# Stick-breaking attention with four keys on a partition instead of two, in a two-layer encoder

## The chip, the cores and the metric

One Trainium2 chip; the program runs on 8 of its cores, each on one sequence of the batch of 8, with no exchange between cores. The metric is the device time in microseconds (us) of the slowest core. A core has TensorE (PE in the profile; its weight loads are PEld), VectorE (DVE), ScalarE (ACT), GpSimd (POOL) and SyncE (SP), which issues DMAs. Each engine works through its own list of instructions in order; waits on semaphores connect them. SBUF is the on-chip memory, PSUM the accumulators of TensorE: 8 banks of 128 partitions by 512 f32.

## The reference

x is (8, 2048, 1024). Layer 0 is a pooling mixer with projections, layer 1 the attention that this case is about; a gated embedding is added after each.

```
q, z = split(rms_norm(x) @ b_w_in); k, v = split(rms_norm(x) @ w_kv)   # 16 heads of 64, q and k rms-normed per head
logits = q.k / sqrt(64)
mask = s_idx < t_idx                                  # strictly causal
log_keep = where(mask, log_sigmoid(-logits), 0)
later = reverse_cumsum(log_keep) - log_keep           # over the keys between s and t
a = where(mask, exp(log_sigmoid(logits) + later), 0)
o = a @ v
x = x + (o * silu(z)) @ b_w_out
x = x + (p[i] @ ple_w[i]) * sigmoid(x @ ple_gate_w[i])
```

With e = exp(logit) a key's share is 1/(1+e) kept and e/(1+e) taken. So the logarithm of a product of (1+e) over a few keys, a cumulative sum of these logarithms over groups of keys, and one exponential per group give the weights of all keys of the group by multiplications.

## The kernel before, in words

All of x stays in SBUF, transposed, as f32 (xT_sb). Layer 0 runs first (about 345 us), then a head of 12 projection pieces ("takes"), then the attention loop, then the output projection (out1), the second gated embedding and the stores.

The attention loop goes over 8 pairs of heads c (`NC_`), and for each over 20 steps (qt, sk): 512 queries (`TT`) of both heads against 256 keys, from the latest keys backwards (`SEQ`, `NS` = 20, `NT` = 160). A partition holds two neighbouring keys, an even and an odd one. Of one step: `pe_qk` makes the logits of one parity for both heads in PSUM banks 0 and 1, `act_e` takes their exponential into E0 or E1 (this is twice per step); `dve_u` makes U = 1+E0, `dve_p` makes (1+E1)*U in place; `act_sp` takes the logarithm (spb, bf16); `pe_tri` adds its cumulative sum over the partitions into banks 2 and 3; `act_g` takes exp(-sum) into a buffer gb (gb, gb_y or gb_w); `dve_as` and `dve_ae` make the weights of the two keys (ab1, ab0); `pe_comp` adds what `pe_tri` left out of the sum, so that banks 2 and 3 carry the total on to the next step; `pe_av` multiplies the weights with the values into bank 4. After the last step of a query tile `dve_y1` multiplies bank 4 with silu(z).

On the diagonal the first step of a query tile covers only half of the queries (512 columns for the two heads instead of 1024), and a mask is added to the logits by a matmul with the identity.

The order is written out by hand, engine by engine, in `pe_program`, `act_program` and `dve_program`: in iteration n of the loop stand pieces of step n, n-1 and n-2. Between them lie the takes of the next pair of heads (16 for each pair; k, q and z of eight matmuls of 512 columns, v of 32 of 128 columns; `pe_fill`), their passes on ScalarE (`act_pass1` to `act_pass3`) and what VectorE does of them (`dve_take`, `dve_vo`); in the last pair out1 stands there. A take cannot be passed by what stands behind it in an engine's list.

Of the kernel before, what the change touches and what calls it, by code (L numbers as in the profile page):

```python
# [6 lines left out]
F32 = mybir.dt.float32  # L7
# [6 lines left out]
NC_ = 8  # L14
# [14 lines left out]
C_ID, C_TRI, C_COMP, C_BLK, C_OND = range(5)  # L29
C_ME, C_MO = 5 * 128, 7 * 128  # L30
NCB = 9
# [4 lines left out]


SEQ = [(qt, sk) for qt in range(NTT) for sk in range(2 * qt + 1, -1, -1)]
NS = len(SEQ)
NT = NC_ * NS  # L40

# [40 lines left out]
G_MOVE = (NC_ - 2) * NS + 14  # L82


# [3 lines left out]

O0 = 6
NO = NS + 2 - O0  # L90


def step_info(n):
    qt, sk = SEQ[n % NS]
    j = sk - 2 * qt
    return n // NS, qt, sk, j, 256 if j == 1 else 0


def halves(j):

    return {1: [(256, TT)], 0: [(0, 256), (256, TT)]}.get(j, [(0, TT)])


def fill_step(n):

    c, i = n // NS, n % NS
    if n < 0 or c >= NC_ - 1:
        return None, 0, 0
    if c == 0:

        return N0 + i, 0, 2 if TAKES[N0 + i][1] == 'v' else 1

    t = N0 + NS + (c - 1) * len(REST)
    for nm, _ in REST:
        if i < (2 if nm == 'v' else 1):
            return t, 3 * i, 1
        i -= 2 if nm == 'v' else 1
        t += 1


def v_taken(n):

    t, part, parts = fill_step(n)
    return t if t is not None and t not in act_at and part + 3 * parts == 6 else None
# [14 lines left out]
def build_program(nc):  # L139
# [7 lines left out]
    cst_d = din("cst", [128, NCB * 128], BF16)  # L147
# [12 lines left out]
    wscr = {nm: nc.dram_tensor(f"wscr_{nm}", [NC_, 128, NC_, 128], BF16, kind="Internal").ap() for nm in 'kqvz'}  # L160

# [16 lines left out]
    cstb = sb("cstb", [128, NCB * 128], BF16, at)  # L178
# [3 lines left out]
    ident, tri, comp, blk, ond = [cstb[:, i * 128:(i + 1) * 128] for i in range(5)]  # L182
    masks = [cstb[:, C_ME:C_ME + 256], cstb[:, C_MO:C_MO + 256]]
# [28 lines left out]
    at_kt = a1[0]  # L212
# [14 lines left out]
    xc = sb("xc", [128, NC_, TT], BF16, [at_wsl])  # L227

    gb_y = sb("gb_y", [128, 2, TT], F32, [at_y7])
    gb_w = sb("gb_w", [128, 2, TT], F32, [at_wsl])  # L230
    kq0 = [KT2[0], QT2[0]]

    def gbuf(n):
        if n % 2 == 0:
            return gb
        return gb_y if n < G_MOVE else gb_w

    def xap(c, tt):
        return xT[:, tt, c, :]

    rstd = [lnv[0][:], lnv[1][:], lnv[0][:], lnv[1][:], lnv[0][:], lnv[1][:], U0[:, 0, :], U0[:, 1, :]]
# [9 lines left out]
               pb=[pc[:], ab[0][:]],  # L251
               sg=[lnv[0][:], lnv[1][:]], tm=[U0[:, 0, :], U0[:, 1, :]])]
# [21 lines left out]
    v_vo = sem("v_vo")  # L274
# [4 lines left out]
    a_sp, p_cum, p_comp, a_g = sem("a_sp"), sem("p_cum"), sem("p_comp"), sem("a_g")  # L279
    v_as, v_ae = sem("v_as"), sem("v_ae")  # L280
    p_avs, p_ave, v_y = sem("p_avs"), sem("p_ave"), sem("v_y")
# [13 lines left out]
    def sp_program():  # L295
# [24 lines left out]
        for c, nm in LOADS:  # L320
            e.wait_ge(p_f, ready(c - 1, nm))
            e.dma_start(out=wsl[nm][:], in_=wscr[nm][c]).then_inc(d_ws[nm], 16)
# [4 lines left out]
        e.wait_ge(d_out, 16 * 32)  # L327


    def pool_program():  # L330
# [33 lines left out]

        e.wait_ge(p_f, len(TAKES))
        e.dma_start(out=Wout1, in_=bwout_d).then_inc(d_wout1, 16)  # L366
        e.dma_start(out=Wgate1, in_=gate_d[1]).then_inc(d_wgate1, 16)
        e.wait_ge(p_ave, (NC_ - 1) * NS)
        e.dma_start(out=Wple1, in_=plew_d[1]).then_inc(d_wple1, 16)
        pool_pload(e, 1, 0)  # L370
        e.wait_ge(p_ave, NT)
        pool_pload(e, 1, 1)
        for tt in range(NTT):
            for n in range(NC_):
                pool_add(e, 1, tt, n)
# [25 lines left out]
    def pe_program():  # L401
# [71 lines left out]
        e.wait_ge(a_g, NT)  # L473
# [82 lines left out]
    def pe_take(e, t, part):  # L556
# [671 lines left out]
```

## Time and profile before

| what | value |
|---|---|
| median of 3 runs | 1195.1 us (1193.87 to 1197.27) |
| profiled execution, slowest core (core 4): span from first to last instruction | 1194.8 us |
| the same span on the other cores | 1185.9 to 1192.4 us |
| PE busy | 1054.0 us, 88% |
| DVE busy | 939.5 us, 79% |
| ACT busy | 872.9 us, 73% |
| POOL busy | 179.5 us, 15% |
| granted TensorE clock, mean | 0.985 |

The profile gives the span of the profiled execution and no other time of it; the time of a run is taken around the whole program, and the median of the three runs stands 0.3 us above that span. The page cuts the span in 40 slices of 30 us. Between slices 12 and 36 both DVE and ACT show 9 tenths throughout; this is the attention loop, and it holds 740 of the 1195 us. The busy shares over the whole span are averages over stages with different limits. A busy time of the profile counts an instruction to its end, though the next one can start before that, so engines at 95% can be full.

### The profile page before, as it was taken

Reading aid. Unit: us, or ns where it says so; the run is one execution under the profiler, and the core shown is the slowest. Engines: PE = TensorE matmul, PEld = TensorE weight load, DVE = VectorE, ACT = ScalarE, POOL = GpSimd, SP = SyncE. Lnnn points to the kernel's source line nnn. Section 1 sums busy time; section 2 is a strip of 40 time slices with the busy share of each in tenths; the row PEclk is TensorE's granted clock in tenths of the full one; section 3 lists DMA queues with packets and bytes.
Section 4 is the critical chain, followed back from the end, with each engine's and each line's share of the span. In section 5 each row is a group of like instructions: output and inputs, shape, how many; then the busy total and the mean of one; then the engine's idle time right before and its main releaser. Section 6 shows DMA issues by size and latency. Waiting matters only on the chain.

```text
span 1194.8 us, 21855 instructions; the slowest of 8 cores (1185.9 to 1194.8 us)
## 1 busy us (share of the span) xinstructions
PE 1054.0 (88%) x5781; PEld 439.3 (37%) x5888; DVE 939.5 (79%) x1212; ACT 872.9 (73%) x1211; POOL 179.5 (15%) x224
## 2 busy tenths in 40 slices
PE   4879999998989988889889889889889887999997
PEld 1324434443444323333333333333333332333443
DVE  3666877433559999999999999999999999896332
ACT  2343322357659999999999999999999998895222
POOL 2004555376400000000000000000000000002335
PEclk9989999999989999999999999999999998899999
DMA  8996666741000010000000000000000006301223
GB/s 158 206 241 155 157 158 154 176 109 18 1 28 1 19 27 10 2 20 18 1 19 18 2 19 10 10 18 10 10 19 10 2 1 106 63 1 45 75 76 115
DMA packets 67334, 68.36 MB, mean 57 GB/s; under 512 B 38672, under 2 KB 55056, under 8 KB 66320
## 3 DMA queue, kind: packets, MB, share of 16 engines
q1 hardware_dynamic: 63040, 44.06, 14.1%
q0 software_dynamic: 3744, 22.55, 10.1%
q8 instruction: 54, 0.88, 0.3%
q14 instruction: 64, 0.52, 0.2%
q10 hardware_dynamic: 432, 0.35, 0.1%
HBM read 66.41 MB, written 16.78 MB: 70 GB/s over the span
## 4 chain that ended last, share of the span: by engine, by line
PE 56%; ACT 18%; issue 13%; DVE 7%; DMA 4%; POOL 1%; ACTq 1%; DVEq 0%; another core or an unknown queue 0%; SPq 0%; POOLq 0%
PE ps L552 8%; ACT E L872 8%; PE ps L506 8%; PE ps L581 7%; PE ps L630 6%; PE ps L647 5%; PE ps L672 5%; ACT spb L883 3%; PE ps L532 3%; PE ps L616 3%; PE ps L634 3%; DMA Win<-a_w_in 3%; ACT lnv L857 2%; PE ps L549 2%; PE ps L577 2%
## 5 line engine op out<-in xcount | busy, mean ns | idle before, releaser
L872 ACT ACTIVATE E<-ps 128x1024 f32<-128x1024 f32 (+1 forms) x320 | 307.2, 960 | 24.6 <-PE ps L634 19.3
L1114 DVE SCALAR_TENSOR_TENSOR E<-E,U 128x1024 f32<-128x1024 f32 (+1 forms) x160 | 178.6, 1116 | 17.4 <-ACT E L872 4.9
L883 ACT ACTIVATE spb<-E 128x1024 bf16<-128x1024 f32 (+1 forms) x160 | 159.9, 999 | 6.5 <-DVE E L1114 5.8
L630 PE MATMUL ps<-QT,KT 64*128 64x512 bf16 (+1 forms) x640 | 119.9, 366 | 47.7 <-ACT E L872 40.9
L506 PE MATMUL ps<-xh,Win 128*128 128x512 bf16 x502 | 121.7, 395 | 13.5 <-DVE xh L988 9.4
L672 PE MATMUL ps<-ab,Vt 128*64 128x512 bf16 (+1 forms) x704 | 124.3, 365 | 1.0 <-DVE ab L1130 0.7
L647 PE MATMUL ps<-spb,cstb 128*128 128x256 bf16 (+1 forms) x377 | 87.5, 326 | 29.8 <-ACT spb L883 20.3
L1108 DVE TENSOR_SCALAR U<-E 128x1024 f32<-128x1024 f32 (+1 forms) x160 | 101.3, 633 | 2.8 <-ACT E L872 2.8
L366 POOL DMA_DIRECT2D xh<-b_w_out x1 | 0.6, 570 | 676.0 <-PE ps L581 676.0
L389 POOL TENSOR_SCALAR wsb<-wst,vecs_sb 128x256 bf16<-128x256 f32 x128 | 79.8, 627 | 138.9 <-DMA wst<-w_kv 102.8
L1124 DVE SCALAR_TENSOR_TENSOR ab<-E,gb_y 128x1024 bf16<-128x1024 f32 x67 | 82.0, 1224 | 9.1 <-ACT gb_y L898 6.0
L630 PEld LDWEIGHTS ps<-QT,KT 64*128 64x128 bf16 x640 | 35.9, 93 | 138.0 <-issue 132.9
L577 PE MATMUL ps<-wsl_v,xh 128*128 128x128 bf16 x1024 | 83.6, 220 | 1.2 <-ACT lnv L851 1.2
L1124 DVE SCALAR_TENSOR_TENSOR ab<-E,gb 128x1024 bf16<-128x1024 f32 (+1 forms) x80 | 80.5, 1007 | 5.2 <-ACT gb L898 2.9
L506 PEld LDWEIGHTS ps<-xh,Win 128*128 128x128 bf16 x512 | 51.1, 100 | 82.7 <-issue 27.9
L1130 DVE TENSOR_TENSOR ab<-E,gb_y 128x1024 bf16<-128x1024 f32 x67 | 81.5, 1216 | 0.0
L1130 DVE TENSOR_TENSOR ab<-E,gb 128x1024 bf16<-128x1024 f32 (+1 forms) x80 | 80.2, 1002 | 0.0
L785 ACT ACTIVATE ubuf<-ps 128x512 f32<-128x512 f32 x32 | 19.1, 597 | 79.8 <-PE ps L506 63.2
L898 ACT ACTIVATE gb_y<-ps 128x1024 f32<-128x1024 f32 x67 | 69.9, 1043 | 7.5 <-PE ps L647 5.9
L577 PEld LDWEIGHTS ps<-wsl_v,xh 128*128 128x128 bf16 x1024 | 64.4, 98 | 26.9 <-issue 17.0
L655 PE MATMUL ps<-spb,cstb 128*128 128x512 bf16 (+1 forms) x249 | 68.6, 355 | 3.6 <-ACT gb_y L898 2.1
L581 PE MATMUL ps<-xh,wsl_k 128*128 128x512 bf16 x240 | 67.7, 386 | 4.3 <-DVE QT L1101 2.3
(102 smaller groups left out, 1741.2 us busy)
## 6 DMA issues: line engine op xcount, KB each, us to landing
wst<-w_kv SPq DMA_DIRECT2D x64, 128.0 KB, 3.7
wst<-b_w_in SPq DMA_DIRECT2D x64, 128.0 KB, 3.2
outT<-xT_sb SPq DMA_DIRECT2D x32, 256.0 KB, 2.5
xT_sb<-xT POOLq DMA_DIRECT2D x3, 2048.0 KB, 53.7
Win<-a_w_in POOLq DMA_DIRECT2D x8, 512.0 KB, 20.2
xT_sb<-xT SPq DMA_DIRECT2D x4, 512.0 KB, 9.9
Wout<-a_w_out POOLq DMA_DIRECT2D x1, 2048.0 KB, 47.4
Wgate<-ple_gate_w POOLq DMA_DIRECT2D x1, 2048.0 KB, 76.2
```

The costliest lines, as they stand in the source:

```text
L506: ins = e.matmul(ps[:, k % 4, :], Win[:, c, kc, z, :], xh[:, kc, :], start=(kc == 0), stop=(kc == NC_ - 1))
L577: ins = e.matmul(ps[:, b, bk * 128:(bk + 1) * 128], xh1[:, kc, v_keys(4 * tt + bk)], wsl['v'][:, kc, :], start=(kc == 0), stop=(kc == NC_ ...
L581: ins = e.matmul(ps[:, b, :], wsl[nm][:, kc, :], xh1[:, kc, tt * TT:(tt + 1) * TT], start=(kc == 0), stop=(kc == NC_ - 1))
L630: ins = e.matmul(ps[:, h, lo:TT], KT2[c % 2][p0:p0 + 64, sk * 256 + par:sk * 256 + 256:2], QT2[c % 2][p0:p0 + 64, qt * TT + lo:(qt + 1) * ...
L647: ins = e.matmul(ps[:, 2 + h, a:b], tri, spb[n % 2][:, h, a:b], start=(j == 1), stop=True, skip_group_check=True)
L672: ins = e.matmul(ps[p0:p0 + 64, 4, a:b], Vt2[c % 2][:, 2 * sk + par, p0:p0 + 64], ab[par][:, h, a:b], start=(j == 1 and par == 1), stop=(s ...
L872: e.activation(out=dst[:, :, lo:TT], in_=ps[:, 0:2, lo:TT], func=AF.Exp).then_inc(a_e, 1)
L883: e.activation(out=spb[n % 2][:, :, lo:TT], in_=E1[n % 2][:, :, lo:TT], func=AF.Ln).then_inc(a_sp, 1)
L1108: e.tensor_scalar(U0[:, :, lo:TT], E0[n % 3][:, :, lo:TT], 1.0, 1.0, ALU.add, ALU.mult).then_inc(v_u, 1)
L1114: e.scalar_tensor_tensor(E1[n % 2][:, :, lo:TT], E1[n % 2][:, :, lo:TT], 1.0, U0[:, :, lo:TT], ALU.add, ALU.mult).then_inc(v_p, 1)
L1124: e.scalar_tensor_tensor(ab[1][:, :, lo:TT], E1[n % 2][:, :, lo:TT], -1.0, gbuf(n)[:, :, lo:TT], ALU.add, ALU.mult).then_inc(v_as, 1)
L1130: e.tensor_tensor(ab[0][:, :, lo:TT], E0[n % 3][:, :, lo:TT], gbuf(n)[:, :, lo:TT], ALU.mult).then_inc(v_ae, 1)
```

## The change

A step now covers 512 queries against 512 keys, four keys to a partition (`SEQ` has 10 entries, `NT` = 80). Four logits and exponentials are made (W0, and three slots of Wa or Wb); `dve_u` adds 1 to W0 in place, `dve_p` runs three times (k = 1, 2, 3) and leaves the products of two, three and four keys; one logarithm, one cumulative sum and one exponential `act_g` serve all four. The weights of keys 1 to 3 are products with gb (`dve_s`: key 1 by itself, keys 2 and 3 in one instruction of 2048 elements). The weight of key 0 is made on ScalarE: `pe_l0` makes the logits of key 0 a second time and adds them into banks 2 and 3, and `act_w0` takes the exponential. For this the constants of the sums are negated. `pe_carry` then takes these logits out again (with KN2, a negated copy of the keys that `pool_kn` makes) and adds the rest of the sum.

On the diagonal one step covers the 512 keys of its 512 queries: the upper half of the queries on 128 partitions, and of the lower half both heads share 256 columns, one on partitions 0 to 63 and one on 64 to 127, so the width is 768 (`WD`). Values on the other half of the partitions come from VA2, a copy that a DMA makes (`sp_va`).

The value takes now make three differences and one plain row: `act_vc` copies three blocks from PSUM on ScalarE, `dve_take` subtracts, `pool_v3` copies the fourth. The new buffers Wb and gb lie where the last 10 of the 32 tiles of x were; these are written to a DRAM buffer xscr before the loop and read back after it. The takes are cut into 60 places for each pair of heads (7 in a full step, 5 or 4 in a diagonal one).

```
-SEQ = [(qt, sk) for qt in range(NTT) for sk in range(2 * qt + 1, -1, -1)]
+SEQ = [(qt, kb) for qt in range(NTT) for kb in range(qt, -1, -1)]
+WD, WF = 768, 1024
+def step_slots(n):
+    if not diag:
+        return (0, 1, 2, 3, 4, 5, 6)
+    return (0, 1, 2, 4, 5) if qt % 2 == 0 else (0, 1, 3, 5)
...
 (pe_program, iteration n)
+            pe_place(e, n, 0)
             if n < NT:
                 pe_qk(e, n, 1)
             if 1 <= n <= NT:
                 pe_tri(e, n - 1)
+            pe_place(e, n, 1)
+            if n < NT:
+                pe_qk(e, n, 2)
             if n >= 2:
-                pe_av(e, n - 2, 1)
+                pe_av23(e, n - 2)
+            pe_place(e, n, 2)
+            if 1 <= n <= NT:
+                pe_l0(e, n - 1)
+            pe_place(e, n, 3)
+            if n < NT:
+                pe_qk(e, n, 3)
+            pe_place(e, n, 4)
+            if 1 <= n <= NT:
+                pe_carry(e, n - 1)
+                pe_av(e, n - 1, 0)
+            pe_place(e, n, 5)
+            if 1 <= n <= NT:
+                pe_av(e, n - 1, 1)
             if n + 1 < NT:
                 pe_qk(e, n + 1, 0)
...
 (pe_logits, on the diagonal; k is one of four keys)
+            e.matmul(ps[:, bank + h, 0:256], KT[p0:p0 + 64, k0 + k:k0 + TT:4], QT[p0:p0 + 64, q0 + 256:q0 + TT], ...)   # h = 0, 1
+            e.matmul(ps[p0:p0 + 64, bank, 256:TT], KT[p0:p0 + 64, k0 + k:k0 + 256:4], QT[p0:p0 + 64, q0:q0 + 256], ...) # h = 0, 1
+        e.matmul(ps[:, bank + 1, 0:256], ident, maskt[:, 0, 3 - k:259 - k], ...)
+        return e.matmul(ps[:, bank, :], ident, maskt[:, :, 3 - k:259 - k], ...)
...
+    def pe_carry(e, n):
+        if kb == 0:
+            return
+        e.wait_ge(a_w0, n + 1)
...
+    def act_w0(e, n):
+        e.wait_ge(p_l0, n + 1)
+        e.activation(out=ab[:, 0, 0:w], in_=psf[:, 2 * TT:2 * TT + w], func=AF.Exp).then_inc(a_w0, 1)
...
 (dve_s, keys 2 and 3)
+            e.scalar_tensor_tensor(ab[:, 2:4, 0:w], Wk[n % 2][:, 1:3, 0:w], -1.0,
+                                   gb[n % 2][:, 0:w].unsqueeze(1).broadcast_to([128, 2, w]), ALU.add, ALU.mult).then_inc(v_s2, 1)
...
 (sp_program)
+        e.wait_ge(g_xadd, 32)
+        e.dma_start(out=xscr, in_=x_end).then_inc(d_xs, 16)
...
+        e.wait_ge(v_s2, NT)
+        e.dma_start(out=x_end, in_=xscr).then_inc(d_xr, 16)
```

TensorE's list in the middle of a pair of heads, before: two steps away from the diagonal. L630 are the logits, L647 the sum (`pe_tri`), L655 its rest (`pe_comp`), L672 the products with the values, L581 a take of z.

```order
362 L655 MATMUL ps<-spb1_100,cstb_47 128x512 x2
363 L581 MATMUL ps<-xh1_88,wsl_z_87 128x512 x2
364 L630 MATMUL ps<-QT0_91,KT0_89 128x512 x2
365 L581 MATMUL ps<-xh1_88,wsl_z_87 128x512 x3
366 L647 MATMUL ps<-spb0_99,cstb_47 128x512 x2
367 L672 MATMUL ps<-ab1_98,Vt0_93 64x512 x2
368 L630 MATMUL ps<-QT0_91,KT0_89 128x512 x2
369 L672 MATMUL ps<-ab0_97,Vt0_93 64x512 x2
370 L581 MATMUL ps<-xh1_88,wsl_z_87 128x512 x3
```

The same place after the change, one full step of 512 keys and the start of the next. L686 are logits (also those of key 0 for `pe_l0`), L722 the sum, L746 the negated keys and L749 the rest of the sum (`pe_carry`), L776 the products with the values (x4: keys 2 and 3 of the step two back).

```order
449 L686 MATMUL ps<-QT0_88,KT0_86 128x512 x2
450 L722 MATMUL ps<-spb0_94,cstb_47 128x512 x2
451 L637 MATMUL ps<-xh1_85,wsl_z_84 128x512 x2
452 L686 MATMUL ps<-QT0_88,KT0_86 128x512 x2
453 L776 MATMUL ps<-ab_80,Vt0_90 64x512 x4
454 L637 MATMUL ps<-xh1_85,wsl_z_84 128x512 x3
455 L686 MATMUL ps<-QT0_88,KT0_86 128x512 x2
456 L637 MATMUL ps<-xh1_85,wsl_z_84 128x512 x3
457 L686 MATMUL ps<-QT0_88,KT0_86 128x512 x2
458 L637 MATMUL ps<-xh1_85,wsl_z_84 128x512 x2
459 L746 MATMUL ps<-QT0_88,KN0_96 128x512 x2
460 L749 MATMUL ps<-spb0_94,cstb_47 128x512 x2
```

What stood in two rounds (rest, logits, sum, values, logits, values) is now one round that is broken into more pieces: logits of key 0 and the carry stand between the products of keys 2 and 3 and the first logits of the next step.

VectorE's list before, two steps: L1108 is U, L1114 the product, L1124 and L1130 the two weights, L1101 a take of k.

```order
477 L1124 SCALAR_TENSOR_TENSOR ab1_98<-E1_1_82,gb_y_103 128x1024
478 L1101 SCALAR_TENSOR_TENSOR KT1_90<-ps,vecs_sb_44,lnv1_49 128x512
479 L1130 TENSOR_TENSOR ab0_97<-E0_1_79,gb_y_103 128x1024
480 L1108 TENSOR_SCALAR U0_83<-E0_0_78 128x1024
481 L1114 SCALAR_TENSOR_TENSOR E1_1_82<-E1_1_82,U0_83 128x1024
482 L1124 SCALAR_TENSOR_TENSOR ab1_98<-E1_0_81,gb_96 128x1024
```

After: one full step. L1251 is 1+W0, L1278 the weights of keys 2 and 3 of the step two back, L1262 the three products, L1273 the weight of key 1 of the step before, L1229 and L1239 takes of v and z.

```order
530 L1251 TENSOR_SCALAR W0_78<-W0_78 128x1024
531 L1278 SCALAR_TENSOR_TENSOR ab_80<-Wb_100,gb1_102 128x2048
532 L1229 TENSOR_TENSOR Vt0_90<-ps,vtmp_93 128x384
533 L1262 SCALAR_TENSOR_TENSOR Wb_100<-Wb_100,W0_78 128x1024
534 L1273 SCALAR_TENSOR_TENSOR ab_80<-Wa_79,gb0_101 128x1024
535 L1262 SCALAR_TENSOR_TENSOR Wb_100<-Wb_100 128x1024 x2
```

The instruction of 2048 elements stands directly behind the one that waits for the first exponential of the current step, and it belongs to a step two back.

## Rows read from the trace of the kernel before

**Rows 1.** The page: busy time and share of the span, by engine.

```profile
PE 1054.0 (88%) x5781; PEld 439.3 (37%) x5888; DVE 939.5 (79%) x1212; ACT 872.9 (73%) x1211; POOL 179.5 (15%) x224
```

**Rows 2.** Stretches: from:to and length, busy us per engine, clock, DMA share, GB/s.

```profile
546.10:637.60 91.50, 80.67 (x505) 32.98 (x514) 87.83 (x105) 87.35 (x117) 0.00 (x0) 1.00 0.05 13
1003.10:1089.90 86.80, 78.23 (x374) 26.12 (x380) 81.86 (x96) 71.25 (x83) 0.55 (x2) 0.92 0.25 45
```

**Rows 3.** Timeline (start, us): first logits; last y1 of three pairs.

```profile
349.27 0.29 PE L630 MATMUL ps<-QT,KT 64*128 64x256 bf16 x2 [1.79 <-DVE QT L1101]
...
546.11 0.68 DVE L1137 TENSOR_TENSOR y<-ps,y 128x512 bf16<-128x512 f32 x1
...
637.65 0.68 DVE L1137 TENSOR_TENSOR y<-ps,y 128x512 bf16<-128x512 f32 x1
...
1089.86 0.69 DVE L1137 TENSOR_TENSOR y<-ps,y 128x512 bf16<-128x512 f32 x1
```

**Rows 4.** Timeline of DVE in the last pair of heads.

```profile
1071.62 0.68 DVE L1108 TENSOR_SCALAR U<-E 128x1024 f32<-128x1024 f32 x1
1072.22 0.68 DVE L1142 TENSOR_TENSOR xT_sb<-ps,xT_sb 128x512 f32<-128x512 f32 x1
1072.82 1.21 DVE L1114 SCALAR_TENSOR_TENSOR E<-E,U 128x1024 f32<-128x1024 f32 x1
1073.95 1.22 DVE L1124 SCALAR_TENSOR_TENSOR ab<-E,gb 128x1024 bf16<-128x1024 f32 x1
1075.09 1.22 DVE L1130 TENSOR_TENSOR ab<-E,gb 128x1024 bf16<-128x1024 f32 x1
```

**Rows 5.** Timeline of ACT in the same place.

```profile
1070.66 1.02 ACT L872 ACTIVATE E<-ps 128x1024 f32<-128x1024 f32 x1
1071.58 0.62 ACT L812 ACTIVATE QT<-xT_sb 128x512 bf16<-128x512 f32 x1
1072.10 1.02 ACT L898 ACTIVATE gb<-ps 128x1024 f32<-128x1024 f32 x1
1073.00 1.03 ACT L872 ACTIVATE E<-ps 128x1024 f32<-128x1024 f32 x1
```

**Rows 6.** Timeline of PE: small tiles in pairs, then full ones.

```profile
708.45 0.41 PE L672 MATMUL ps<-ab,Vt 128*64 128x512 bf16 x2
708.79 0.39 PE L630 MATMUL ps<-QT,KT 64*128 64x512 bf16 x2
...
709.45 0.51 PE L577 MATMUL ps<-wsl_v,xh 128*128 128x128 bf16 x6
709.90 0.59 PE L655 MATMUL ps<-spb,cstb 128*128 128x512 bf16 x2
710.33 0.38 PE L581 MATMUL ps<-xh,wsl_z 128*128 128x512 bf16 x1
```

**Rows 7.** Timeline: how one engine follows another, where it waits.

```profile
705.62 1.11 ACT L872 ACTIVATE E<-ps 128x1024 f32<-128x1024 f32 x1
...
706.88 0.39 PE L630 MATMUL ps<-QT,KT 64*128 64x512 bf16 x2 [0.56 <-ACT E L872]
...
1082.04 1.21 DVE L1114 SCALAR_TENSOR_TENSOR E<-E,U 128x1024 f32<-128x1024 f32 x1
...
1083.40 1.06 ACT L883 ACTIVATE spb<-E 128x1024 bf16<-128x1024 f32 x1 [1.30 <-DVE E L1114]
...
1084.70 0.59 PE L647 MATMUL ps<-spb,cstb 128*128 128x512 bf16 x2 [0.80 <-ACT spb L883]
...
1085.50 1.03 ACT L898 ACTIVATE gb_w<-ps 128x1024 f32<-128x1024 f32 x1 [1.05 <-PE ps L647]
...
1086.77 1.23 DVE L1124 SCALAR_TENSOR_TENSOR ab<-E,gb_w 128x1024 bf16<-128x1024 f32 x1 [0.65 <-ACT gb_w L898]
...
1088.14 0.41 PE L672 MATMUL ps<-ab,Vt 128*64 128x512 bf16 x2 [0.23 <-DVE ab L1124]
```

**Rows 8.** DMA issues: KB each, median us from issue to landing.

```profile
xh<-b_w_out POOLq DMA_DIRECT2D x1, 2048.0 KB, 16.5
```

More of the change, by code:

```diff
@@ L273, in build_program @@
     g_w = sem("g_w")
-    v_vo = sem("v_vo")
+    d_xs, d_xr = sem("d_xs"), sem("d_xr")
+    d_va = [sem(f"d_va{i}") for i in range(2)]
+    a_vc, g_v3, g_kn = sem("a_vc"), sem("g_v3"), sem("g_kn")
     p_f, v_f = sem("p_f"), sem("v_f")
@@ L363, in pool_program @@
                 pool_pload(e, 0, tt + 2)
+        for t in range(len(TAKES)):
+            if t in K_AT:
+                pool_kn(e, t)
+            if t in V_AT:
+                pool_v3(e, t)
         e.wait_ge(p_f, len(TAKES))
@@ L619, in pe_out1, with pe_logits @@
             ins.then_inc(p_o1, 1)
-    def pe_qk(e, n, par):
-        c, qt, sk, j, lo = step_info(n)
-        if 2 * n + par >= 1:
-            e.wait_ge(a_e, 2 * n + par)
-        if n % NS == 0 and par == 0:
-            e.wait_ge(v_f, max(ready(c, 'k'), ready(c, 'q')))
+    def pe_logits(e, n, k, bank, start):
+        c, qt, kb, diag, w = step_info(n)
+        KT, QT, k0, q0 = KT2[c % 2], QT2[c % 2], kb * TT, qt * TT
+        if not diag:
+            for h in range(2):
+                p0 = 64 * h
+                ins = e.matmul(ps[:, bank + h, :], KT[p0:p0 + 64, k0 + k:k0 + TT:4], QT[p0:p0 + 64, q0:q0 + TT],
+                               start=start, stop=True, skip_group_check=True)
+            return ins
@@ new lines, in pe_logits, with pe_qk @@
+        for h in range(2):
+            p0 = 64 * h
+            e.matmul(ps[p0:p0 + 64, bank, 256:TT], KT[p0:p0 + 64, k0 + k:k0 + 256:4], QT[p0:p0 + 64, q0:q0 + 256],
+                     start=False, stop=False, skip_group_check=True)
+        e.matmul(ps[:, bank + 1, 0:256], ident, maskt[:, 0, 3 - k:259 - k], start=False, stop=True, skip_group_check=True)
+        return e.matmul(ps[:, bank, :], ident, maskt[:, :, 3 - k:259 - k], start=False, stop=True, skip_group_check=True)
+    def pe_qk(e, n, k):
+        c = n // NS
+        if n + k >= 1:
+            e.wait_ge(a_e, 4 * n + k)
+        if n % NS == 0 and k == 0:
+            e.wait_ge(v_f, max(ready(c, 'k'), ready(c, 'q')))
+        pe_logits(e, n, k, 0, True).then_inc(p_qk, 1)
@@ L670, in pe_av, with pe_av23, pe_weighted @@
+    def pe_av23(e, n):
+        e.wait_ge(v_s2, n + 1)
+        pe_weighted(e, n, 2)
+        pe_weighted(e, n, 3).then_inc(p_av2, 1)
+    def pe_weighted(e, n, k):
+        c, qt, kb, diag, w = step_info(n)
+        V, VA, end = Vt2[c % 2], VA2[c % 2], kb == 0 and k == 3
+        if not diag:
             for h in range(2):
                 p0 = 64 * h
-                ins = e.matmul(ps[p0:p0 + 64, 4, a:b], Vt2[c % 2][:, 2 * sk + par, p0:p0 + 64], ab[par][:, h, a:b],
-                               start=(j == 1 and par == 1), stop=(sk == 0 and par == 0))
@@ L674, in pe_av @@
-        ins.then_inc(p_avs if par == 1 else p_ave, 1)
+                ins = e.matmul(ps[p0:p0 + 64, 4, :], V[:, 4 * kb + k, p0:p0 + 64], ab[:, k, h * TT:(h + 1) * TT],
+                               start=False, stop=end, skip_group_check=True)
+            return ins
+        for h in range(2):
+            p0, b0 = 64 * h, h * TT
+            e.matmul(ps[p0:p0 + 64, 4, 256:TT], V[:, 4 * kb + k, p0:p0 + 64], ab[:, k, b0:b0 + 256],
+                     start=(k == 0), stop=end, skip_group_check=True)
```

535 lines of the change are left out of this document (309 added, 226 removed).

## The prediction

> **What bounds the kernel now.** I read the page's busy times first [rows 1]: PE leads with 88%, but that is a mean over stages. The stretches are the second view: in one pair of heads (the first of [rows 2]) DVE is busy 87.8 us of 91.5 and ACT 87.4, PE 80.7. The timeline gives the period: the last y1 of two pairs stand at 546.11 and 637.65, 91.5 us apart, and the loop runs from 349.27 to 1089.86 [rows 3], 740.6 us. So all that the change can move lies there.
>
> The third view is the timeline without waits, because a busy time runs to an instruction's end while the next one starts earlier. On DVE a three-operand instruction of 1024 elements holds the engine 1.14 us (1072.82 to 1073.95 to 1075.09), U 0.60, one of 512 elements 0.60 [rows 4]. On ACT 1024 elements hold 0.92 and 512 hold 0.52 [rows 5]. The three DVE instructions of 1.14, U and one out1 of 0.60 make 4.62 us, and this stretch does repeat without a wait: there DVE is the bound. On PE two full matmuls of 512 columns hold 0.43 us (709.90 to 710.33), so 512 columns are 0.215. Two small tiles (64*128 or 128*64) run beside each other: a pair lasts 0.39 to 0.41 in all, and the next pair of another shape starts 0.34 after it, 0.215 of streaming and 0.12 for the change of shape [rows 6].
>
> With these the engines' loads for one pair of heads before are: DVE 16 full steps x 4.02 + 4 half steps x 2.15 + takes 13 = 86; ACT 16 x 3.7 + 4 x 1.95 + 18 for the passes = 85; PE 147,456 columns (a pair of small tiles counted once) x 0.42 ns = 61.5 and 128 changes of shape x 0.12 = 15, together 76.5. DVE and ACT bound it, with 5 to 6 us of waits.
>
> **What the change does to the loads.** Width in full is 1024, on the diagonal 768 (held 0.70 on ACT and 0.87 on DVE, between the 512 and the 1024).
> ACT: 7 instead of 8 exponentials and logarithms for 512 keys: 6 x 7 x 0.92 + 4 x 7 x 0.70 = 58 instead of 67, plus 1.5 for four copies of v of 384 elements: 85 becomes 77.5.
> DVE: one U instead of two for 512 keys, the other six products stay: 6 x (0.60 + 6 x 1.1) + 4 x 5.6 = 66 instead of 73, and the takes of v fall from 2.7 to 1.9: 86 becomes 79.
> PE: the program's list gives 147,968 columns, as good as before (the logarithm's sum is halved, the second logits of key 0, their removal and five instead of four sets of masks eat it), but 184 changes of shape instead of 128: 61.7 + 22 = 83.5 instead of 76.5.
> By loads alone PE is the new bound, below DVE's old 86. The question is the chain.
>
> The Trainium skill, "TensorEngine Tiling (Array Packing)", under Restrictions and Gotchas (Gotcha 1), says that different row tiles can't access one PSUM bank at the same time. It speaks against the new 64x64 pairs on the diagonal, which write one bank from two row tiles. No row here shows such a pair; the value products in [rows 6] share a bank and do run together, but they are column tiles. What it would cost is a rival below.
>
> **The chain of a full step.** Handing over costs, from the ends and starts in [rows 7]: exponential to logits 0.15, logarithm to its sum 0.24, PE to ACT 0.21, ACT to DVE 0.24, DVE to PE 0.14, DVE to ACT 0.15. Put the first exponential e0(n) at 0. It ends at 1.02; U starts at 1.26, and behind it in DVE's list stands the weights instruction of keys 2 and 3 of step n-2, at 1.86. No row has 2048 elements; 512 last 0.68 and 1024 last 1.22 [rows 4], so two ends: 2.29 by that slope, 2.44 as two instructions; below, 1.3 if the broadcast operand came free. I take 2.29: ends 4.15. PE's list has these products (av23) behind the third logits, so they start at 4.29, and everything behind waits: 0.43 + 0.12, then a place of a take. Sixteen takes of 4096 columns in 60 places are 1092 columns, 0.46 us, + 0.12: 5.42. Second logits of key 0, 0.39: 5.81. ACT's w0 6.02 to 7.04. The carry 7.19: negated keys 0.34, the rest 0.43 + 0.12, products of key 0 0.34, place 0.58, products of key 1 0.34: 9.33. First logits of step n+1 0.39 and 0.21: the next e0 stands at 9.93. So 9.9 us, where the loads ask 7.4 of DVE and 6.4 of ACT (takes apart). The other strands end earlier: the third product of DVE at about 9.4 is needed at 10.8; ACT has about 1 us free before w0 and 2 behind e3, which holds the passes.
>
> **A diagonal step.** One set of logits is a pair of 256 columns, a 64x64 pair of 256 and 768 columns of masks: 0.23 + 0.23 + 0.32, and 0.17 to the end, 0.95 instead of 0.39. e0 0.80, logits at 0.95 to 1.90, e1 2.11 to 2.91, logits to 4.0, av23 to 4.5, place to 5.1, logits of key 0 5.5, w0 5.7 to 6.7; no carry, since the step before was a last one; products, place, products, first logits, hand over: 8.7. The step before it carries 0.56 more for the first logits on the diagonal.
>
> **Sum for a pair of heads:** 6 x 9.9 = 59.4; 4 x 8.7 = 34.8; 4 x 0.56 = 2.2; takes of DVE that fall between U and the weights, two of q, k, z and two of v, 1.4: 97.8 against 91.5, so +6.3. The last pair took 86.8 (the second of [rows 2]), as out1 gives ACT and DVE less to do; the chain doesn't care: its first 14 places are empty, 14 x 0.3 on the chain's share, 96, so +9. Seven times 6.3 and 9: +53.
>
> Beside the loop: 2.6 MB of x are written at its head and read at its end. 2 MB took 16.5 us [rows 8], so about 21 each; the write starts when the last add of layer 0 is done, some 25 us before the first gb; the read has about 30 us until the add of tile 22. I take 0, at worst 10. The copies of v on ACT add about 1 us in the head. POOL's 64 small copies and the small DMAs of values fall in an empty engine and queue; a take's values are read at least a dozen places later. 1194.8 + 53 gives 1248; the median stands 0.3 above the span, which I leave out.
>
> **Rivals.**
> (a) The engines' loads decide, as before: the longest, PE's 83.5, and the same 5.8 us of waits make 89.3 instead of 91.5, 2.2 x 7 and about 4 in the last pair: 1175. For it: before, DVE ran without waits in the last pair, though it too was tied in a chain of logits, logarithm and sum. Against: a step of one round leaves nothing to do beside the first logits when they are late, and the order fixes it.
> (b) The chain holds but is shorter than I add up, 9.2 for a full step (for instance the weights instruction 1.6 us, or hand-overs hidden by PE's early weight loads): then 93.5 to 91, 1190 to 1205.
> (c) The 64x64 pairs serialize: 0.11 each, 9 pairs a diagonal step of which 6 lie on the chain, 32 steps: +21, 1268.
> (d) The transfer of x isn't hidden at the loop's head or end: +10 on top of any, 1258.
> The other side of my forecast is (a); it decides from the point where a full step takes under 9.2.
>
> **Chances.** Forecast 0.57 (its own range 1222 to 1263), (a) 0.18, (b) 0.12, half of it within 0.3% or faster, (c) 0.08, (d) 0.05. About 0.3% is what a measurement of this kernel can tell from no change (1191.5 to 1198.7). Faster: (a) 0.18 and 0.03 of (b); same: 0.04; slower: 0.75. The range from 1188 to 1268 leaves out most of (a) and the upper tail.
>
> **What would show it.** After: y1 to y1 of the last tile about 98 us a pair; DVE busy under 86% and ACT under 84% of it, with DVE's waits in front of U (on the exponential of key 0, about 1.9 us a step) and PE's in front of av23 (on DVE's weights) and of the carry (on ACT's w0); ACT's waits in front of w0 and of the first exponential. The weights instruction of 2048 elements at 2.3 us. Logits on the diagonal 0.95 us to the end. Wrong it would be if DVE or PE ran without waits in the loop, if PE did not wait for the weights at av23, or if a full step took under 9.2.

## The result, and the profile after

The changed kernel takes 1360.4 us (median of 4 runs, 1359.37 to 1409.98), the kernel before 1195.75 beside it: ratio 1.1376, 95% interval 1.1357 to 1.1395. It is slower, as forecast, but by 165 us where 53 were forecast, and it lies outside the range of 1188 to 1268. In some runs the cores of one die show a lower clock and the time is longer (1409.98 us is such a run, and the ratio leaves it out), so below the fastest run is given where a kernel was run more than once.

The page after, busy time per engine and the two rows of the 40 slices (34 us each) that matter, PE's busy tenths and the clock that TensorE was granted. The first answers to [rows 1].

```profile
PE 1150.8 (85%) x6368; PEld 479.2 (35%) x6368; DVE 890.3 (66%) x1020; ACT 847.0 (62%) x1163; POOL 225.4 (17%) x288
...
PE   5789999988788888888888888888888888887997
...
PEclk9889999999999998998999999999789888798999
```

DVE fell from 939.5 to 890.3 us and ACT from 872.9 to 847.0, though the kernel got longer. The loads went the way that the change sends them, and no engine is busy all of the span. In one pair of heads DVE's busy time fell by 6.1 us (87.83 in the first of [rows 2], 81.76 in the fourth row below; 7 were forecast), ACT's by 2.9 (87.35 to 84.50; 7.5 were forecast).

Stretches of the kernel after, one pair of heads each (the first with the fill of the pipeline, the last without takes); to be held against [rows 2]. Columns: from:to and length; busy us of PE, PEld, DVE, ACT, POOL; clock; DMA share; GB/s.

```profile
349.80:475.00 125.20, 106.01 (x677) 44.38 (x675) 89.18 (x91) 99.40 (x134) 6.96 (x9) 0.97 0.05 13
475.00:587.30 112.30, 92.81 (x576) 38.29 (x574) 81.75 (x80) 84.48 (x110) 6.37 (x8) 0.94 0.05 12
587.30:701.60 114.30, 94.25 (x574) 38.70 (x572) 81.69 (x81) 84.50 (x110) 6.10 (x8) 0.93 0.05 12
701.60:810.20 108.60, 89.16 (x574) 37.80 (x573) 81.76 (x81) 84.50 (x111) 6.65 (x8) 0.98 0.05 12
810.20:918.80 108.60, 89.03 (x576) 37.62 (x574) 81.76 (x82) 84.42 (x110) 6.65 (x8) 0.98 0.05 12
918.80:1034.70 115.90, 96.35 (x576) 39.11 (x574) 81.74 (x82) 84.70 (x110) 6.11 (x8) 0.90 0.04 11
1034.70:1151.30 116.60, 96.03 (x544) 37.09 (x542) 80.91 (x80) 82.97 (x107) 5.04 (x9) 0.86 0.13 22
1151.30:1251.00 99.70, 82.40 (x416) 27.71 (x415) 75.75 (x73) 63.89 (x76) 1.58 (x3) 0.89 0.14 28
```

Two things are to be seen. A pair takes 108.6 us at best where 91.5 stood before; DVE is busy 81.8 of 108.6. And the pairs between the first and the last with a clock below 0.98 take longer, 112 to 117, with nearly the same busy time on DVE and ACT. From 349.8 to 1251.0 the loop is 901.2 us, 740.6 before [rows 3]: 160.6 of the 163.8 us by which the spans differ.

The timeline of one full step (start, us, engine, line, what, idle time before and its releaser). It starts 1.14 us behind the start of the step's first exponential (782.88). L1044 is w0, the weight of key 0 on ScalarE.

```profile
784.02 0.69 DVE L1251 TENSOR_SCALAR W<-W 128x1024 f32<-128x1024 f32 x1 [0.45 <-ACT W L1018]
...
784.63 2.38 DVE L1278 SCALAR_TENSOR_TENSOR ab<-Wb,gb 128x2048 bf16<-128x2048 f32 x1
...
785.65 0.59 PE L722 MATMUL ps<-spb,cstb 128*128 128x512 bf16 x2 [1.18 <-ACT spb L1025]
...
787.16 0.62 PE L776 MATMUL ps<-ab,Vt 128*64 128x512 bf16 x4
...
789.03 1.02 ACT L1044 ACTIVATE ab<-ps 128x1024 bf16<-128x1024 f32 x1 [0.64 <-PE ps L686]
...
790.44 0.39 PE L746 MATMUL ps<-QT,KN 64*128 64x512 bf16 x2
```

This is the strand of the prediction: exponential, 1+W0, the weights instruction of 2048 elements, and 0.15 us behind its end the products with the values. They start 4.28 us behind the exponential (4.29 forecast), and w0 6.15 (6.02 forecast). The end of the same step:

```profile
793.34 0.38 PE L698 MATMUL ps<-cstb 128*128 128x512 bf16 x1
793.55 0.81 PE L637 MATMUL ps<-xh,wsl_z 128*128 128x512 bf16 x3
...
794.51 0.60 ACT L944 ACTIVATE lnv<-ps 128x512 f32<-128x512 f32 x1 [1.82 <-PE ps L637]
795.01 0.81 ACT L1018 ACTIVATE W<-ps 128x768 f32<-128x768 f32 x1
```

The logits of the next step are done at 793.72. ACT could take their exponential 0.2 later. But in its list the first pass of a take of z stands ahead of it, and that waits 1.82 us for the matmuls of z, which TensorE makes behind the logits. The exponential starts at 795.01, 1.1 us late. From 782.88 to 795.01 this step takes 12.1 us. The forecast for it was 9.9 and 0.56 for the larger first logits of the diagonal step that follows. Two things came on top. Behind the products TensorE doesn't wait for w0: that ends at 790.05, but a place stands ahead of the negated keys (L746, 790.44), and its own list is the chain. A place of three matmuls takes 0.75 with the change of shape where 0.58 were counted, and the first logits of the next step stand at 9.84 us instead of 9.33. The other 1.1 us are the pass.

### The profile page after: what moved, and what is told of

It reads as the page before. It is cut to its first block, busy times and chain, and to the rows that moved or that the text cites. A ratio compares the mean times of both kernels' runs of the same rounds, so it can differ in the third digit from the quotient of the medians.

```text
span 1358.6 us, 22416 instructions; the slowest of 8 cores (1347.2 to 1358.6 us)
## 1 busy us (share of the span) xinstructions
PE 1150.8 (85%) x6368; PEld 479.2 (35%) x6368; DVE 890.3 (66%) x1020; ACT 847.0 (62%) x1163; POOL 225.4 (17%) x288
## 4 chain that ended last, share of the span: by engine, by line
PE 63%; DVE 12%; ACT 11%; issue 8%; DMA 3%; POOL 1%; ACTq 1%; DVEq 0%; SPq 0%; POOLq 0%
PE ps L637 10%; PE ps L608 7%; DVE ab L1278 7%; PE ps L562 7%; PE ps L776 4%; PE ps L686 4%; ACT W L1018 4%; PE ps L675 4%; PE ps L633 3%; PE ps L588 3%; PE ps L695 3%; DMA Win<-a_w_in 2%; PE ps L691 2%; PE ps L698 2%; PE ps L781 2%
## 5 line engine op out<-in xcount | busy, mean ns | idle before, releaser
L1018 ACT ACTIVATE Wa<-ps 128x1024 f32<-128x1024 f32 (+1 forms) x120 | 112.5, 938 | 34.1 <-PE ps L698 20.0
L1018 ACT ACTIVATE Wb<-ps 128x1024 f32<-128x1024 f32 (+1 forms) x120 | 112.4, 937 | 24.1 <-DVE ab L1278 12.6
L686 PE MATMUL ps<-QT,KT 64*128 64x512 bf16 x480 | 102.8, 420 | 28.8 <-ACT W L1018 25.1
L1251 DVE TENSOR_SCALAR W<-W 128x1024 f32<-128x1024 f32 (+1 forms) x80 | 51.2, 640 | 96.8 <-ACT W L1018 96.3
L1262 DVE SCALAR_TENSOR_TENSOR Wa<-Wa 128x1024 f32<-128x1024 f32 (+1 forms) x80 | 89.1, 1114 | 28.4 <-ACT Wa L1018 28.0
L1044 ACT ACTIVATE ab<-ps 128x1024 bf16<-128x1024 f32 (+1 forms) x80 | 75.2, 940 | 42.9 <-PE ps L686 22.2
L1262 DVE SCALAR_TENSOR_TENSOR Wb<-Wb 128x1024 f32<-128x1024 f32 (+1 forms) x80 | 89.1, 1114 | 17.8 <-ACT Wb L1018 16.9
L776 PE MATMUL ps<-ab,Vt 128*64 128x512 bf16 x384 | 76.2, 437 | 24.2 <-DVE ab L1278 22.7
L418 POOL TENSOR_SCALAR KN<-KT 128x128 bf16<-128x128 bf16 x32 | 33.4, 1045 | 349.8 <-DVE KT L1246 192.3
L1278 DVE SCALAR_TENSOR_TENSOR ab<-Wa,gb 128x2048 bf16<-128x2048 f32 (+1 forms) x40 | 83.4, 2086 | 0.0
L1278 DVE SCALAR_TENSOR_TENSOR ab<-Wb,gb 128x2048 bf16<-128x2048 f32 (+1 forms) x40 | 83.4, 2084 | 0.0
L637 PE MATMUL ps<-xh,wsl_q 128*128 128x512 bf16 x256 | 77.4, 414 | 0.1
```

What stands on the lines that cost most here:

```text
L637: ins = e.matmul(ps[:, b, :], wsl[nm][:, kc, :], xh1[:, kc, tt * TT:(tt + 1) * TT], start=(kc == 0), stop=(kc == NC_ - 1))
L686: ins = e.matmul(ps[:, bank + h, :], KT[p0:p0 + 64, k0 + k:k0 + TT:4], QT[p0:p0 + 64, q0:q0 + TT], start=start, stop=True, skip_group_chec ...
L776: ins = e.matmul(ps[p0:p0 + 64, 4, :], V[:, 4 * kb + k, p0:p0 + 64], ab[:, k, h * TT:(h + 1) * TT], start=False, stop=end, skip_group_chec ...
L1018: e.activation(out=dst, in_=psf[:, 0:w], func=AF.Exp).then_inc(a_e, 1)
L1044: e.activation(out=ab[:, 0, 0:w], in_=psf[:, 2 * TT:2 * TT + w], func=AF.Exp).then_inc(a_w0, 1)
L1262: e.scalar_tensor_tensor(W[:, k - 1, 0:w], W[:, k - 1, 0:w], 1.0, W0[:, 0:w] if k == 1 else W[:, k - 2, 0:w], ALU.add, ALU.mult).then_inc( ...
```

## The experiments

Each is the changed kernel with one edit unless said otherwise. The pair times are from y1 to y1 of the last query tile, as in the stretches above.

**The bare chain.** All takes out of the loop.

```
-TAKES = [(0, nm, t) for nm, t in FIRST] + LOOP0 + [(c, nm, t) for c in range(2, NC_) for nm, t in REST]
+TAKES = [(0, nm, t) for nm, t in FIRST]
-FILLS += [[(_t, _p)] for _p in range(6 if TAKES[_t][1] == 'v' else 3)]
...
```

> The changed kernel without the takes of the loop: all eight pairs of heads use the keys, queries and values of the first pair, y1 is multiplied with a query buffer instead of silu(z), out1 stays in the last pair. What is left is the bare chain. Theory A (the chain as added up in the prediction is right, and what came on top is the takes: engines that wait in their lists for a piece of a take): a full step 8.5 us, a diagonal one 7.6, a pair of heads about 84 instead of 109 to 116, the whole about 1170. Theory B (the chain itself was added up too short, each hand-over or instruction longer than the rows of before gave): a pair at 92 or more, the whole at 1230 or more.

Measured: 1314.1 us, pairs of 102.5 to 105.0. Not the 84 of theory A, and by its numbers theory B, but the clock went away, so this is no reading of it. One pair:

```profile
587.70:691.30 103.60, 78.85 (x342) 22.26 (x340) 71.60 (x64) 63.29 (x70) 0.00 (x0) 0.60 0.00 1
```

The granted clock is 0.60, so TensorE stood at the lower of its levels (1.2 GHz) for most of it. The run can't tell the theories apart. It shows something else, which the next one completes.

**The takes on TensorE alone.** Their matmuls stay; passes, VectorE's share and sums of squares go.

```
-take_done = {i: t for t, i in done_at.items()}
+take_done = {}
...
```

> As the one before, but TensorE makes the matmuls of all takes at their places; their passes on ScalarE, their share of VectorE, GpSimd and the sums of squares on TensorE are left out. Theory A (waits for passes): the pair comes to the 97.8 us that the prediction's chain gave, the whole to about 1270. Theory C (the matmuls themselves in front of the chain's pieces cost it, at the clock that is granted): a pair 105 or more, the whole above 1320.

Measured: 1265.6 us. Six pairs take 97.9, 97.8, 100.5, 98.5, 97.8 and 100.9 us. The first row is one of them; the second is the same view of the kernel before with the same parts left out, which comes further down.

```profile
563.40:661.20 97.80, 85.55 (x566) 36.48 (x564) 71.10 (x64) 63.45 (x71) 0.00 (x0) 1.00 0.04 12
```

```profile
520.00:601.00 81.00, 76.05 (x494) 32.26 (x501) 77.48 (x85) 71.95 (x81) 0.00 (x0) 1.00 0.05 14
```

Theory A: the prediction's 97.8 us a pair are nearly what the chain takes with the matmuls of the takes and nothing else of them. About a thousand and six hundred matmuls more than the bare chain, and 49 us less, because the clock is 1.00 instead of 0.60.

**A pass behind the first exponential.**

```
-            act_place(e, n, 0)
             if n < NT:
                 act_e(e, n, 0)
+            if n:
+                act_place(e, n - 1, 6)
+            act_place(e, n, 0)
             act_place(e, n, 1)
```

> ScalarE's share of places 6 and 0 moved behind the first exponential of the step. Theory A: a pass that waits for the matmuls of place 6 (up to 1.8 us) no longer holds the first exponential up: 2 to 4 us a pair, the whole 1330 to 1345. Rival: these waits were beside the chain, under 5 us in all, 1355 to 1362.

Measured: a median of 1451.7 us in three runs. In each of them only four cores have a clock like that of the changed kernel (0.94 to 0.96), and their spans are 1378.7 to 1392.5 us, against 1341.3 to 1360.0. By these it is about 30 us slower where 15 to 30 faster were expected, a miss of both theories. The wait of 1.82 us in the timeline is real, but the pass is needed as well, and behind the exponential it stands ahead of the logarithm: on core 0, in the third pair of each kernel, TensorE waits 9.9 us for the logarithm ahead of the full sums (L722) instead of 6.1.

**The weights of keys 2 and 3 first.**

```
+            if n >= 2:
+                dve_s(e, n - 2, 2)
             dve_place(e, n, 0)
             if n < NT:
                 dve_u(e, n)
             dve_place(e, n, 1)
-            if n >= 2:
-                dve_s(e, n - 2, 2)
```

> VectorE's list with the weights of keys 2 and 3 (of step n-2) ahead of 1+W0 of step n. If the strand first exponential, 1+W0, weights, products of keys 2 and 3 is on the chain in the full steps: 0.7 to 1 us a full step, 35 to 50 us in all, about 1315. Rival: another strand (logarithm, sum, logits of key 0) is as long, under 10 us in all.

Measured: 1319.7 us, pairs of 105.7 to 106.5 (one of 109.5). 41 us less, as expected: the strand over the weights was on the chain. The clock is steadier too, 0.97 in five pairs running, so a part of the gain may be the clock's.

**The passes' work without their waits**, added to the kernel of 1265.6 us.

```
+            e.activation(out=sqk[:], in_=xap(0, 0), func=AF.Square).then_inc(w_a, 1)       # first pass, at its place
...
+            e.activation(out=lnv[0][:], in_=xap(0, 0), func=AF.Square).then_inc(w_a, 1)    # second and third
...
+            e.activation(out=lnv[1][:], in_=xap(0, 0), func=AF.Square).then_inc(w_a, 1)
...
+            e.tensor_tensor(QT2[0][:, 0:TT], xap(0, 0), xap(1, 0), ALU.mult).then_inc(w_v, 1)   # VectorE's share
```

> As the kernel with the takes on TensorE alone (1265.6 us, 97.8 a pair), and in addition the passes of ScalarE, VectorE's share of the takes and the sums of squares on TensorE at their places and in their sizes, but on data that no other engine writes, so that they wait for nobody. If the 11 us a pair that came on top are waits between the engines that the passes bring: 98 to 101 a pair, the whole 1268 to 1290. If it is the time of the passes themselves (24 us a pair on ScalarE, 10 on VectorE): 106 or more, the whole above 1325.

Measured: 1316.5 us, pairs of 105.1 to 107.6. Neither expectation: it lies between the two, nearer to the second. So 51 of the 95 us between 1265.6 and 1360.4 come with the work itself, at places where it was counted as hidden (the clock is a little lower with it, 0.95 to 0.98 a pair against 0.94 to 1.00). The other 44 are what the hand-overs of the passes between the engines bring, and the clock.

**ScalarE's passes alone**, the rest of that work left out.

> As the kernel with the passes' work and no waits (1316.5 us), but ScalarE's passes alone; VectorE's share of the takes and the sums of squares on TensorE are left out. Between the kernels with the matmuls alone (1265.6) and with all work (1316.5) lie 51 us. If it is ScalarE's time in front of the chain's pieces: 1300 or more. If VectorE's: under 1285. Halves would mean that they add up.

Measured: 1302.0 us, but on core 1 alone, which had a clock of 0.962; the others have spans of 1283.2 to 1294.5. By the slowest core that is 36 us of the 51, by the median of the eight spans 27 of 50 (1262.1, 1289.1 and 1311.7 us). So ScalarE has a half of them or more, and VectorE's share and the sums of squares have the rest: the two add up.

**VectorE's share of a take one place later** (`take_done.get(s - 5)` for `s - 4`).

> VectorE's share of a take of k, q or z one place later (five behind the matmuls instead of four). VectorE waited for the third pass 5 to 6 us a pair. If that holds the chain up: 2 to 4 us a pair less, the whole about 1335 to 1345. If it lies beside the chain, or comes back as a wait of TensorE for the bank: 1355 or more.

Measured: 1365.5 us, spans of 1358.1 to 1364.3. Nothing gained. In two pairs VectorE's waits for the third pass of k and q fell from 11.1 to 2.8 us, and its waits for the first exponential rose from 22.9 to 33.1: the former lay beside the chain.

**Passes moved behind the third exponential and behind w0.**

```
...
             if n < NT:
                 act_e(e, n, 2)
-            act_place(e, n, 3)
+            act_place(e, n, 1)
             if 1 <= n <= NT:
                 act_w0(e, n - 1)
-            act_place(e, n, 4)
+            act_place(e, n, 2)
+            act_place(e, n, 3)
...
```

Place 4 goes behind the fourth exponential with this.

> The changed kernel with ScalarE's share of the takes moved out of the places ahead of the logarithm and ahead of gb: place 1 stands behind the third exponential, places 2 and 3 behind w0. If a pass in front of the logarithm or of gb puts the strand logarithm, sum, gb, logits of key 0, w0 off: 3 to 5 us a pair less, the whole 1320 to 1340. Rival: the passes come later, the bank of a take is free later, and TensorE waits there: no gain or slower, as when places 6 and 0 were moved behind the first exponential.

Measured: 1424.0 us, pairs of 119.5 to 123.2, 64 us slower, as the rival has it. The clock is lower too (0.90 in the pairs of 123). Whom TensorE waits for now, in 220 us of it, and below that in the same stretch of the changed kernel (columns: us in total, times, longest):

```profile
PE ps L650 <- ACT sqk L947: 14.1, 10, 2.1
PE ps L776 <- DVE ab L1277: 6.0, 8, 1.2
```

```profile
PE ps L722 <- ACT spb L1025: 12.0, 8, 1.9
PE ps L691 <- ACT W L1018: 7.3, 6, 1.7
PE ps L686 <- ACT W L1018: 6.3, 9, 0.9
PE ps L776 <- DVE ab L1278: 5.9, 7, 1.2
```

The new one, 14.1 us, is the matmul for the sum of squares (L650), which stands in TensorE's list at its place and waits for the first pass; everything of the chain that is behind it waits too. In the changed kernel the same matmul waits 0.4 us in all. A pass that ScalarE makes later holds TensorE, one that it makes earlier holds ScalarE. The passes are a second chain through the same lists.

**Both orders together**, passes moved and weights first.

> Passes moved, and the weights of keys 2 and 3 first on VectorE (that alone 1319.7 us). If the two strands are separate, the gains add up: 1285 to 1300. If one of them covers the other: 1315 or more. Faster than before the change (1196) by neither theory.

Measured: 1383.0 us. The expectation counted on a gain from the moved passes, and by themselves they lose 64 us. Against that kernel it is 41 less, the same 41 that the weights gave by themselves: the two moves add up, but one of them is a loss.

**Products of keys 2 and 3 behind the second logits of key 0**, on top of the weights first.

```
+            pe_place(e, n, 2)
+            if 1 <= n <= NT:
+                pe_l0(e, n - 1)
             if n >= 2:
                 pe_av23(e, n - 2)
```

> The weights of keys 2 and 3 first on VectorE, as before (1319.7 us), and on TensorE the products with them behind the second logits of key 0 instead of ahead of them. By the chain ScalarE's exponential for key 0 starts 0.5 us earlier in each step and the products lie beside it: about 4 us a pair, the whole 1285 to 1300. Rival: the strand over the logarithm bounds now, 1315 or more.

Measured: 1332.8 us, 13 more than without. With the weights first, the products no longer wait for VectorE in either kernel. The second logits of key 0, now ahead of them, wait for gb instead, 5.5 us in two pairs where there was no such wait: they are added into the banks that `act_g` reads. Still, the pairs at a clock of 1.00 take 105.6 and 105.9 us, as much as those without the move at 0.97. The loss stands in others, above all at 0.95 and 0.88 (109.0 and 112.5 us), and how it splits was not tested. A miss for the chain as I drew it; the number lies in the rival's range, and TensorE's wait for the logarithm is as long as without the move (12.3 against 12.0 us in two pairs), so the trace does not bear it out.

**No second logits of key 0.**

```
-            if 1 <= n <= NT:
-                pe_l0(e, n - 1)
 (act_w0)
-        e.wait_ge(p_l0, n + 1)
+        e.wait_ge(p_cum, n + 1)
 (pe_carry)
-            e.matmul(ps[:, 2 + h, :], KN2[c % 2][p0:p0 + 64, kb * 128:(kb + 1) * 128], QT2[c % 2][p0:p0 + 64, qt * TT:(qt + 1) * TT],
...
```

> The changed kernel without the second logits of key 0 and without their removal by the negated keys (the weight of key 0 lacks its logit then): w0 on ScalarE follows gb without going over TensorE. By the chain 0.39 and 0.21 us a step for the logits and the hand-over, 0.34 for the negated keys in a full step, 0.76 for the logits in a step behind a diagonal one: 8 us a pair, the whole about 1300. If the granted clock falls with the work that is left out, less than half of it.

Measured: 1304.5 us, at a mean clock of 0.955 to 0.974 (0.947 to 0.957 in the changed kernel). 56 us, as expected from the chain: this is what the detour of the first key's weight over TensorE to ScalarE costs. By pair it is about 7 us, about what the whole change was meant to take off ACT (7.5 us a pair).

**No masks on the diagonal.**

> The five pairs of mask matmuls of each diagonal step left out (the causal mask is not applied inside the 512 by 512 blocks on the diagonal). They are 768 columns, 0.32 us each, 6.4 us a pair of heads. If all lie on the chain: 40 to 50 us less in all, 1310 to 1320. If the diagonal steps wait elsewhere: under 15 us. A third outcome: TensorE has less to do, its granted clock falls and the gain is lost.

Measured: 1347.5 us, 13 us less, at a mean clock of 0.912 to 0.926 instead of 0.947 to 0.957. The third outcome: pairs at 109.2 to 116.0, with a clock of 0.82 to 0.90 in them. What the masks would bring at an even clock isn't shown.

**Zero matmuls where TensorE waits for the logarithm.**

```
+            if 2 <= n < NT:
+                for i in range(3):
+                    e.matmul(ps[:, 2 + i % 2, :], ones_h0[64:128, :], QT2[(n // NS) % 2][64:128, 0:TT], start=False, ...)
```

> The changed kernel with three more matmuls of 512 columns a step, zero weights, added to the sums right behind the logits of key 1, where TensorE waits for the logarithm (0.4 to 1.9 us). They change no value. If the dips of the granted clock cost what the stretches say, 4 us a pair and more in the first: the clock stays at 0.98 and above, pairs at 108 to 110, the whole 1325 to 1340. If the clock is not helped or costs nothing: 1360 or more, as 0.64 us of work a step were added.

Measured: 1347.1 us, 13 less although 0.64 us of TensorE's time were added to each of 78 steps. The same pairs as the second and the sixth above:

```profile
475.90:587.10 111.20, 97.11 (x606) 39.88 (x604) 81.93 (x82) 84.84 (x111) 6.67 (x8) 0.97 0.05 12
917.20:1027.60 110.40, 95.68 (x606) 39.64 (x604) 81.70 (x81) 84.78 (x110) 6.66 (x8) 0.98 0.05 12
```

0.97 and 0.98 instead of 0.94 and 0.90, 111.2 and 110.4 us instead of 112.3 and 115.9. The clock is a part of the loss, but the pairs that had 0.98 already became 1.2 and 2.7 us longer with the added work.

**The same with the weights first.**

> The same with the weights of keys 2 and 3 first on VectorE (alone 1319.7 us, pairs at 106 with a clock of 0.97). The waits of TensorE are shorter there. If the clock is the rest: 1300 to 1315. If not: 1325 or more.

Measured: 1326.1 us, 6 more than without the zero matmuls. Its pairs stand at 0.96 to 0.98, hardly above those without, so the matmuls win nothing back there and cost their time.

**The kernel before without its passes**, as the run of 1265.6 us is of the changed one.

```
 (before.py, pe_program, act_program, dve_program)
-            if t in stat_at:
-                pe_stat(e, t)
...
-            t_done, _, _ = fill_step(n - 2)
-            t, _, _ = fill_step(n - 1)
+            t_done = t = None
```

> The kernel before, with the matmuls of the takes in the loop and without their passes on ScalarE, their share on VectorE and the sums of squares; all pairs of heads use the keys, queries and values of the first, y1 is multiplied with a query buffer. VectorE bounds it; 11 us of takes a pair go from it, 18 us of passes from ScalarE. If the kernel before pays the passes as engine time: 80 to 83 us a pair instead of 91.5, the whole about 1120, a fall as large as the changed kernel's (111 to 98). If it hid them: above 1165.

Measured: 1118.4 us, pairs of 80.8 to 81.5 instead of 91.5, as expected if the passes are paid as engine time. Its row is the second shown above: DVE is busy 77.5 of 81.0. The kernel before pays 77 us for the passes, 10.5 a pair, and DVE's busy time falls by 10.3. The changed kernel pays 95.

## Why the prediction was wrong in size

**Direction and cause.** The loop is tied by a chain and not by the engines' loads: so it is. DVE and ACT are busy 81.8 and 84.5 us of at least 108.6; rival (a) with its 1175 is out, and rival (b) too.

**The chain.** The prediction gave 97.8 us a pair. The kernel with the takes on TensorE alone has 97.8 or 97.9 in three of six pairs, and 98.5 to 100.9 in the others, whose clock is 0.94 to 0.98. That the figures agree to the tenth is luck: 1.4 of the 97.8 were for VectorE's share of the takes, which this kernel leaves out. Step by step they are close too. In the pair shown, from one first exponential to the next, full steps ahead of a full one take 9.4 to 10.6 us (9.9 forecast), full steps ahead of a diagonal one 10.4 to 11.0 (10.5), diagonal steps 8.0 to 9.4 (8.7 and 9.3). The weights instruction was taken at 2.29 us and lasts 2.28 in the median; the weights first brought the 41 us that this strand should bring, and the second logits of key 0 their 56. Its detailed order is less sure than its length. One of its signs did not show: TensorE waits 22.7 us in the loop for VectorE ahead of the products (L776), but for w0 ahead of the carry only once, 0.6 us. Its longest wait, 47.7 us ahead of L722, is for the logarithm, on a strand that the prediction left out of its sum. And a rearrangement worked out from it (products later) lost 13 us.

**The step that failed** is the sentence "ACT has about 1 us free before w0 and 2 behind e3, which holds the passes", and with it the term of 1.4 us for DVE's takes. I added the matmuls of the takes to the chain and gave everything else of them to idle time. 24 us of passes a pair on ACT do fit into its idle time by their sum (34 us a pair in the kernel of 1265.6). They don't fit by their place: each stands at a fixed point of a list, most of them ahead of a piece of the chain, and a take of k or q goes four times from engine to engine. Their work costs 51 us, where about 10 were in the sum. Their waits, with the dips of the clock, cost 44 more, where none were. Two pairs show where: TensorE waits 4.0 us for the logarithm (L722) without the passes and 12.0 with them.

**What this makes of the comparison.** The 91.5 us of before held its passes already, and I set them against 97.8 without them. Like with like it is 81.0 against 97.8 a pair without passes, 1118.4 against 1265.6 in all: 147 us. With them it is 1195.75 against 1360.4: 165 us. So the passes make the two kernels differ by 17 us more; the larger part of the error is that the same cost was counted on one side only.

**The clock** was no term of the prediction. Pairs at 0.98 take 108.6 us, those at 0.94 to 0.86 take 4 to 8 more; that alone does not say which is the cause. The zero matmuls change no value, lifted the clock and got 13 us back, net of their own time, which I take as a lower bound on its share.

**The last pair** measured 99.7, forecast 96, against 86.8: +13 for +9. The 96 does not come out of its own terms either: 97.8 less 14 x 0.3 is 93.6. The first pair and the tail (107.6 instead of 104.9 us) add to it: without passes the whole stands at 1265.6 where 1248 was forecast.

**Rival (c)**, that the 64x64 pairs on the diagonal run one after the other. The trace after shows one of the logits and one of the values' pairs:

```profile
702.60 0.30 PE L691 MATMUL ps<-QT,KT 64*128 64x256 bf16 x2
702.83 0.33 PE L695 MATMUL ps<-QT,KT 64*64 64x256 bf16 x2
703.09 0.28 PE L697 MATMUL ps<-cstb 128*128 128x256 bf16 x1
...
704.15 0.29 PE L783 MATMUL ps<-ab,Vt 64*64 64x256 bf16 x1
704.16 0.29 PE L784 MATMUL ps<-ab,VA 64*64 64x256 bf16 x1
```

The two value products start 0.01 us apart and write one bank on different partitions. The next shape follows 0.26 us after the start of the pair of logits, where the 64*128 pair ahead of it, which writes two banks, took 0.23: they run together, as one after the other would add 0.11 by the prediction's estimate. The rule that different row tiles can't access one PSUM bank at the same time (the Trainium skill, "TensorEngine Tiling (Array Packing)", Restrictions and Gotchas) is not borne out where the tiles write different partitions of the bank.

**Rival (d)**, the transfer of x. Both ways landed in under 10 us (21 each were estimated), and none of the waits of the compute engines is for them:

```profile
xscr<-xT_sb SPq DMA_DIRECT2D x1, 2560.0 KB, 9.7
xT_sb<-xscr SPq DMA_DIRECT2D x1, 2560.0 KB, 9.5
```

**What stays open.** How the 44 us split between waits of the passes and the clock is bounded only from below for the clock (13, if none of it belongs to the 51). How the 13 us lost by moving the products behind the second logits split between the wait for gb and the clock was not tested. Most of the edited kernels were run once, so differences of a few us between them carry little. No version of the changed kernel that computes the same came near the kernel before; the best, with the weights first, has 1319.7 us.

## What to carry to other kernels

When a chain through several in-order lists takes over from the engines' loads, idle time need not hide side work: here 24 us of passes a pair did not fit into 34 us of idle time. Count each side instruction at its place in the list, with what it waits for, or measure the kernel with the side work taken out. Set the new loop against the old one with the same parts in both. A change that halves two instructions and adds a hand-over (here 56 us for one more way over TensorE) should be priced by the longest strand of a step, since one round in place of two leaves less to run beside it.

## What the runs showed of the hardware

TensorE's granted clock follows how it is kept at work, and it can turn an experiment around. With the takes' matmuls in the loop the bare chain has, in one pair of heads, a clock of 1.00 and 97.8 us; without them 0.60 and 103.6. Leaving out the masks lowered the mean clock from 0.95 to 0.92 and brought 13 us where 40 to 50 were expected, and three matmuls a step that change no value made the kernel 13 us faster. Taking work away from TensorE in order to price it needs a look at the clock first.
